# Merging neighbouring matmul groups of a hybrid encoder layer into one group each

**Profile.** How to read it: one execution, slowest core, us unless ns; L and a number is a source line. 1 busy time by engine, 2 the same in 40 slices (tenths; PEclk the granted TensorE clock), 3 DMA queues, 4 the chain that set the end, 5 groups by cost and what they waited for, 6 DMA issues and landing times.

```text
span 8483.6 us, 98182 instructions; the slowest of 8 cores (8460.1 to 8483.6 us)
## 1 busy us (share of the span) xinstructions
PE 6794.5 (80%) x32406; PEld 3117.9 (37%) x32406; DVE 3040.4 (36%) x4138; ACT 2643.7 (31%) x4756; POOL 149.1 (2%) x480
## 2 busy tenths in 40 slices
PE   0047888889798888979798888989888888979885
PEld 0023433434343433434343343434343343434344
DVE  1114334252524324252523324252433425252432
ACT  2215132241514133151514224151513224151412
POOL 0000000000000000000000000000000000000000
PEclk9998999989898999989899998989899998989895
DMA  9973444434343443434343433434344443434356
GB/s 290 312 222 103 129 117 122 129 100 139 95 134 95 132 122 115 136 96 135 102 129 109 131 118 107 136 96 135 102 130 119 122 126 103 135 95 135 95 153 211
DMA packets 354392, 1126.13 MB, mean 133 GB/s; under 512 B 35360, under 2 KB 39760, under 8 KB 350704
## 3 DMA queue, kind: packets, MB, share of 16 engines
q1 hardware_dynamic: 333232, 1050.41, 41.5%
q0 software_dynamic: 20672, 69.45, 2.2%
HBM read 1032.72 MB, written 87.00 MB: 132 GB/s over the span
## 4 chain that ended last, share of the span: by engine, by line
PE 65%; DVE 12%; ACT 9%; issue 7%; DMA 7%; DVEq 0%; SPq 0%; ACTq 0%; POOL 0%; POOLq 0%
PE ps L141 63%; ACT tmp L154 6%; DVE tmp L174 5%; DMA stg<-ff_up 2%; DVE tmp L158 2%; DVE tmp L178 2%; DMA stg<-w_in 1%; DMA wr<-wscr 1%; PE ps L145 1%; DMA stg<-ff_down 1%; ACT L154 1%; ACT pT L154 1%; ACT obuf L154 1%; DMA yp<-xio 1%; DVE hT L170 1%
## 5 line engine op out<-in xcount | busy, mean ns | idle before, releaser
L141 PE MATMUL ps<-xnT,wr 128*128 128x512 bf16 (+1 forms) x17680 | 3867.2, 383 | 256.5 <-DVE xnT L166 168.0
L141 PEld LDWEIGHTS ps<-xnT,wr 128*128 128x128 bf16 x17680 | 1722.0, 102 | 2379.8 <-issue 546.9
L141 PE MATMUL ps<-R,wr 128*128 128x512 bf16 (+1 forms) x5984 | 1260.5, 371 | 10.6 <-DMA wr<-wscr 8.2
L158 DVE TENSOR_TENSOR R<-ps,tmp 128x512 bf16<-128x512 f32 (+1 forms) x748 | 493.1, 663 | 1973.0 <-PE ps L141 1755.1
L154 ACT ACTIVATE tmp<-ps 128x512 f32<-128x512 f32 (+1 forms) x799 | 455.5, 575 | 1802.3 <-PE ps L141 1801.2
L141 PEld LDWEIGHTS ps<-R,wr 128*128 128x128 bf16 x5984 | 570.9, 100 | 679.2 <-issue 14.8
L166 DVE SCALAR_TENSOR_TENSOR hT<-ps,hT 128x512 f32<-128x512 f32 (+1 forms) x408 | 270.9, 664 | 1203.1 <-PE ps L141 1203.1
L154 ACT ACTIVATE sq<-hT 128x512 bf16<-128x512 f32 (+1 forms) x266 | 163.5, 617 | 1486.6 <-DVE hT L166 1215.3
L154 ACT ACTIVATE pT<-ps 64x512 bf16<-64x512 f32 (+3 forms) x1040 | 494.7, 477 | 174.5 <-PE ps L141 151.3
L145 PE MATMUL ps<-ident,xin 128*128 128x128 f32 (+1 forms) x520 | 100.7, 335 | 539.6 <-DMA xin<-xp 539.6
L154 ACT ACTIVATE tmp<-tmp 128x512 f32<-128x512 f32 (+1 forms) x867 | 483.1, 611 | 32.1 <-ACT tmp L154 3.2
(11 more groups left out here) (110 smaller groups left out, 4058.8 us busy)
## 6 DMA issues: line engine op xcount, KB each, us to landing
wr<-wscr SPq DMA_DIRECT2D x1326, 512.0 KB, 3.6
wr<-wscr SPq DMA_DIRECT2D x544, 352.0 KB, 3.1
xin<-xp POOLq DMA_DIRECT2D x64, 512.0 KB, 7.3
yp<-xio POOLq DMA_DIRECT2D x64, 512.0 KB, 3.0
stg<-ff_down SPq DMA_DIRECT2D x8, 2816.0 KB, 20.8
stg<-w_in SPq DMA_DIRECT2D x11, 2048.0 KB, 16.6
stg<-ff_gate SPq DMA_DIRECT2D x10, 2048.0 KB, 25.3
stg<-ff_up SPq DMA_DIRECT2D x10, 2048.0 KB, 29.1
```

Of the source, the lines that this page charges most:

```text
L141: return lambda h: h.matmul(out, lhsT=lhsT, rhs=rhs, start=start, stop=stop)
L158: return lambda h: h.tensor_tensor(out=out, in0=a, in1=b, op=op)
```

**Starting point.**

| | before |
|---|---|
| time, median of 2 runs | 9326.93 us (9323.69 to 9330.18) |
| profiled execution, its own time | 8485.1 us |
| its span, slowest core | 8483.6 us (8460.1 to 8483.6 us) |
| PE busy | 6794.5 us (80%) |
| DVE busy | 3040.4 us (36%) |
| ACT busy | 2643.7 us (31%) |
| PE in the chain that ended last | 65% |
| mean granted TensorE clock | 0.916 |

**Task.**

```python
def swiglu(x, w_gate, w_up, w_down):
    return (jax.nn.silu(x @ w_gate) * (x @ w_up)) @ w_down

h = x + 0.5 * swiglu(rms_norm(x, norm_ff1), ff1_gate, ff1_up, ff1_down)      # D_MODEL 1024, D_FF 2816
u = rms_norm(h, norm_mix)
x_rnn, g_rnn, q, k, v, gate_r, gate_a = split(u @ w_in)                      # 5632 columns
rec = gelu(g_rnn) * rg_lru(causal_conv(x_rnn))
att = windowed_attention(q, k, v, sinks)
merged = sigmoid(gate_r) * (rec @ w_branch[:1024]) + sigmoid(gate_a) * (att @ w_branch[1024:])
h = h + merged @ w_out
h = h + 0.5 * swiglu(rms_norm(h, norm_ff2), ff2_gate, ff2_up, ff2_down)
y = rms_norm(h, norm_final)
```

**Modification.** The gate and up matmuls of a feed-forward chunk become one group of 16; the two halves of a down chunk one group of 22; and the two 128-column chunks of each slab of `w_in`, `w_branch` and `w_out` one group of 16. The matmuls, their order inside each projection and their number stay as they were.

```diff
@@ ffn
-                    P.group('pe', [MM(pg[:, :T], v[:, 0, kc, :], xnT[:, kc, :T], kc == 0, kc == 7) for kc in range(8)], [wk] + xnk, [pgk])
-                    P.group('pe', [MM(pu[:, :T], v[:, 1, kc, :], xnT[:, kc, :T], kc == 0, kc == 7) for kc in range(8)], [wk] + xnk, [puk])
+                    P.group('pe', [MM(pg[:, :T], v[:, 0, kc, :], xnT[:, kc, :T], kc == 0, kc == 7) for kc in range(8)] +
+                            [MM(pu[:, :T], v[:, 1, kc, :], xnT[:, kc, :T], kc == 0, kc == 7) for kc in range(8)], [wk] + xnk, [pgk, puk])
...
-                for half in range(2):
-                    slot, wk = w_next()
-                    v = slot[:, 0:DH].rearrange("p (k c) -> p k c", k=11)
-                    P.group('pe', [MM(pd[:, :T], v[:, kk, :], R1[:, half * 11 + kk, :T], (half == 0 and kk == 0), (half == 1 and kk == 10))
-                                   for kk in range(11)], [wk] + [("R1", half * 11 + kk) for kk in range(11)], [pdk])
-                    w_done()
+                sl2 = [w_get(0), w_get(1)]
+                v2 = [sl2[h][0][:, 0:DH].rearrange("p (k c) -> p k c", k=11) for h in range(2)]
+                P.group('pe', [MM(pd[:, :T], v2[half][:, kk, :], R1[:, half * 11 + kk, :T], (half == 0 and kk == 0), (half == 1 and kk == 10))
+                               for half in range(2) for kk in range(11)], [sl2[0][1], sl2[1][1]] + [("R1", k) for k in range(22)], [pdk])
+                w_done()
+                w_done()
@@ mix, w_in: the same for chunks 2s and 2s+1 of a slab
@@ mix, w_branch (the same for attT into pba)
-                for j in range(2):
-                    p, pk = psum()
-                    P.group('pe', [MM(p[:, :T], v[:, kc, j * 128:(j + 1) * 128], recT[:, kc, :T], kc == 0, kc == 7) for kc in range(8)], [wk] + reck, [pk])
-                    pbr.append((p, pk))
+                pbr = [psum(), psum()]
+                P.group('pe', [MM(pbr[j][0][:, :T], v[:, kc, j * 128:(j + 1) * 128], recT[:, kc, :T], kc == 0, kc == 7) for j in range(2) for kc in range(8)],
+                        [wk] + reck, [pbr[0][1], pbr[1][1]])
@@ mix, w_out
+                pos = [psum(), psum()]
+                P.group('pe', [MM(pos[j][0][:, :T], v[:, kc, j * 128:(j + 1) * 128], qT[:, kc, :T], kc == 0, kc == 7) for j in range(2) for kc in range(8)],
+                        [wk] + mk, [pos[0][1], pos[1][1]])
                 for j in range(2):
                     m = sidx * 2 + j
-                    po, pok = psum()
-                    P.group('pe', [MM(po[:, :T], v[:, kc, j * 128:(j + 1) * 128], qT[:, kc, :T], kc == 0, kc == 7) for kc in range(8)], [wk] + mk, [pok])
+                    po, pok = pos[j]
                     P.op('dve', STT(hT[:, m, :T], po[:, :T], 0.5, hT[:, m, :T], ALU.mult, ALU.add), [pok, ("hT", m)], [("hT", m)])
                     if st2 is not None:
                         stats_add(st2, T, m)
```

More of the change, by code:

```diff
@@ L783, in mix @@
                     continue
+                if 2 * s not in prew:
+                    prew[2 * s] = psum()
+                    prew[2 * s + 1] = psum()
+                    P.group('pe', [MM(prew[2 * s + j][0][:, :T], v[:, kc, j * 128:(j + 1) * 128], xnT[:, kc, :T], kc == 0, kc == 7)
+                                   for j in range(2) for kc in range(8)], [wk] + xnk, [prew[2 * s][1], prew[2 * s + 1][1]])
                 for j in range(2):
                     c = 2 * s + j
-                    if c in prew:
-                        p, pk = prew[c]
-                    else:
-                        p, pk = psum()
-                        P.group('pe', [MM(p[:, :T], v[:, kc, j * 128:(j + 1) * 128], xnT[:, kc, :T], kc == 0, kc == 7) for kc in range(8)], [wk] + xnk, [pk])
+                    p, pk = prew[c]
                     if c < 8:
@@ L990, in mix @@
                 v = slot[:, 0:WI].rearrange("p (k c) -> p k c", k=8)
[L991 to L995, removed]
+                pba = [psum(), psum()]
+                P.group('pe', [MM(pba[j][0][:, :T], v[:, kc, j * 128:(j + 1) * 128], attT[:, kc, :T], kc == 0, kc == 7) for j in range(2) for kc in range(8)],
+                        [wk] + attk, [pba[0][1], pba[1][1]])
                 w_done()
```

**After the run.** Change in run time: +2.9%.

The change makes the kernel slower: the ratio of after to before is 1.0288, with a 95% interval of 1.0255 to 1.0322. The medians over all runs are 9318.46 us (12 runs, 8709.80 to 9766.89) after and 9082.11 us (10 runs, 8476.45 to 9330.18) before.

What follows compares the result with a forecast made beforehand. TensorE was taken to set the pace where the change acts. Feed-forward stalls of 65 us plus 126 us around the output projection made 191 us, giving 9518 us; 40 us for the clock led to 9560 us, range 9480 to 9660.

Steps and rivals of the forecast that it cites:

- The start of the sum: Whole kernel: the forecast difference was added to 9326.93 us, the median of the two timed runs of before.
- No gain from fewer signals: Feed-forward blocks: matmuls already follow every 0.22 us (49 in 10.74 us), across old group boundaries, so merging brings nothing.
- The first down matmul waits for the last product: Feed-forward down projection: first matmul now waits for last silu and product, 1.9 us, two blocks in 17 tiles, 65 us.
- Three stalls of 1.85 us a tile in the output projection, and 0.8 us more ahead of the norm: Mixer output projection: even chunk's statistics matmul waits for add and square; three stalls 5.6 us, wait before norm 0.8 longer.
- The wait ahead of the first output matmul grows by 1.5 us: Ahead of the first output group: the 2.35 us wait grows by about two VectorE operations, 1.5 us, in 16 tiles.
- 40 us for the clock over 82 new stalls: TensorE matmuls after the new stalls: slower clock adds at most 146 us, at 1.8 us per stall; 40 us put in.
- The strongest way to not slower: Whole kernel: clock holds, output stalls partly hide in existing waits, leaving about 140 us, 9470 us; within 2% chance 0.22.

**Why the direction and the difference came out, and the absolute time did not.**

The change made the kernel 210 us slower on the median core, and the main cause is idle time of TensorE, 172 us more on core 1, nearly all in front of three kinds of matmul that wait until VectorE or ScalarE has read the group just finished: the statistics matmuls inside the output projection, the first down matmul of a feed-forward block, and the first output matmul. It is not the merging itself. With the pairs of the output projection merged alone the cores took 76 us more; with the same merged pairs, but the residual adds, squares and statistics matmuls recorded one pair later, they took 3 us less than the kernel before. With the feed-forward groups merged alone it was 60 us, and 6 us once the first down chunk of each block was left in its halves. With the w_in and w_branch pairs merged alone it was 51 us, and 11 us once the last attention pair stayed in two groups. The three parts add up to 187 of the 210 us of the whole change; where the other 23 us lie no run shows.

- **The start of the sum: wrong, and this is the step that failed.** The prediction added its difference to 9326.93 us, the median of the two timed runs of before, and gave 9560 us with a range of 9480 to 9660. The median measured is 9318.46 us. Ten runs of before have a median of 9082.11 us, 245 us below the start that was taken. Most likely those two runs had a die at a lower clock: their clocks are not on record, but each execution of this kernel over 9100 us whose clocks are has a die at 0.83 or less. The table before the prediction gave a warning: the profiled execution of the same kernel took 8485.1 us at a clock of 0.916. The difference forecast, 233 us or 2.5%, is near the 210 us of the median core and the ratio of 1.0288. That it is nearer still to the 236 us between the two medians is luck, since these mix executions at different clocks.
- **No gain from fewer signals: right.** 49 down matmuls in a row take 10.74 us in both kernels.
- **The first down matmul waits for the last product, 1.9 us in 34 blocks, 65 us: right.** The wait is 1.85 us in the trace and 64.7 us over the program. With the feed-forward groups merged alone it was 66.2 us, and the span grew by 60 us.
- **Three stalls of 1.85 us a tile in the output projection, and 0.8 us more ahead of the norm, 6.4 us in all: right in kind, too large.** The stalls are 1.45 to 1.67 us. Behind every pair but the first, the statistics matmul of the odd chunk before stands in the gap and fills 0.2 us of it, which the sum left out. With the pairs of the output projection merged alone, the stretch grew by 5.3 us a tile. In the whole change it grew by 6.4 us, as forecast, but by luck: 1.2 us of that are matmuls that ran longer at the half clock behind the wait ahead of the projection.
- **The wait ahead of the first output matmul grows by 1.5 us, 24 us in all: right in kind, too low.** The 2.35 us that the prediction started from stand in one of the 16 prompt tiles; in the others the wait was 2.00 us, and it became 3.73 us. Merging the pairs of w_in and w_branch cost 51 us, and 40 to 45 of them went when the last attention pair was split again: 27 us of this wait, and most of the rest is the clock. The 16 matmuls behind the wait took 86.4 us over the tiles with all pairs merged and 69.6 us with the last one split.
- **40 us for the clock over 82 new stalls: too much, and in the wrong place.** Behind the new stalls, 48 of 1.45 to 1.67 us inside the output projections and 32 of 1.85 to 2.13 us ahead of the down projections, none of the next 16 matmuls on core 1 ran at the half clock: 16 took 3.61 us, and 19 took 4.26. PE's busy time grew by 23.9 us there, 19.3 of them behind the wait ahead of the output projection, which was long before and became longer. (The most that the prediction allows here, 82 times 1.8 us, is 148 and not 146 us.)
- **The strongest way to not slower, part of the stalls hiding in waits that stand anyway:** it did not come. The clock did hold through every new stall, but all that hid was some 21 us: by so much the waits on VectorE's squares fell on core 1. Net of that, the waits for squares, ahead of the down projections and ahead of the output projection grew by 171 us, and the span of the same core by 196 us.

**What to carry to other kernels.**

A group of matmuls with one signal behind its last is free only where nobody reads an early result before TensorE needs what the reader makes. Before merging, look in the queue for what stands right behind the group: if it is a matmul that depends on the group's own output by way of another engine, put other work between them, or leave that one group split, as was enough here for one pair in w_branch and one chunk of down. And before adding a difference to a measured time, see that the time and the profile are of the same clock: here the two were 10% apart.

**What the runs showed of the hardware.**

Idle times of 1.45 to 2.13 us, 80 of them on core 1 of the kernel after, three of them within each output projection, left TensorE at the granted clock of 2.4 GHz: the matmuls behind them started 0.216 us apart. Ahead of the output projection the picture is another. Before, a wait of 2.00 or 2.35 us was followed in 11 of 16 tiles by seven or eight matmuls 0.43 us apart, 1.2 GHz (16 in 5.30 us), and in 5 tiles by none (3.61 us). With the w_in and w_branch pairs merged alone the wait was 3.73 us in every tile, and the 16 matmuls took 3.61 us in 3 tiles, 5.30 us in 6 and 6.17 to 6.30 us in 7. So the length of the wait alone does not say which of them a tile gets; what else decides it was not pursued.

The tiles on core 1, start to start, keep close to a few lengths: before, 14 of 16 lie between 481.0 and 481.5 us, and with the feed-forward groups merged alone 13 of 16 on core 5 between 484.6 and 484.9 us, but with the output pairs merged alone some lie in between. Why they gather so is open.
